# A decoder layer's prologue: the modulation product on TensorE, one transposition of x, four strips

## The edit

The sums over weight slices become matmuls: `cond_m` holds `cond` in one column of each 32-column block and zeros beside it, and slice t goes to the 32 output rows of group t % 4. ScalarE copies the bank, and four matmuls with a column of ones sum the groups and put the result into columns. x is transposed once; its row scale is spread over partitions by a matmul of ones with a diagonal and multiplied in with the gain. Four strips instead of three are accumulated in the prologue, the fourth later than the others, and the last two tiles go strip by strip. GpSimd's and ScalarE's parts of the sums go; the fourth strip's weights use the ring slot of the first, so their load waits for the first strip's split.

```diff
-FRAW, FRING = 2, 4
+FIRST = 4
+COND = 32
...
             load_ada1(0)
             load_first(0)
             load_first(1)
+            load_first(2)
             load_ada1(1)
-            load_first(2)
+            load_first(3)
             load_ada1(2)
             load_ada1(3)
...
-            for t in range(KT):
-                pe.wait_ge(start_taken, KT + 2 + t - 3 if t >= 4 else KT - 3 + t)
-                for i in range(NT):
-                    last = nc.tensor.transpose(banks[t % 4][:, P * i:P * (i + 1)], xr_nat[:, i, P * t:P * (t + 1)], ident[:])
-                last.then_inc(start_turned, 1)
...
             def start_modulation(c):
-                lo, hi = ADA1[c]
-                if c == 1:
-                    pe.wait_ge(pool_acc1_step, KT - 1)
+                if c == 0:
+                    pe.wait_ge(cond_step, 5)
                 else:
-                    pe.wait_ge(acc1_step, KT * max(c, 1))
-                for i in range(2 * (hi - lo)):
-                    at = P * (2 * lo + i)
-                    last = nc.tensor.transpose(start_bank(c)[:, P * i:P * (i + 1)], acc1[:, at:at + P],
-                                               ident[:])
+                    pe.wait_ge(rows_copied, c)
+                for t in range(KT):
+                    if t % 2 == 0:
+                        pe.wait_ge(ada1_in[4 * c + t // 2], 32)
+                    rows = slice(COND * (t % 4), COND * (t % 4 + 1))
+                    last = nc.tensor.matmul(rows_bank[rows, :], cond_m[:, t], ada1_slice(c, t), start=(t < 4), stop=(t >= 4))
+                last.then_inc(rows_done, 1)
+
+            def start_columns(c):
+                pe.wait_ge(rows_copied, c + 1)
+                if c:
+                    pe.wait_ge(mod_step, 2 * c - 1)
+                for i in range(4):
+                    last = nc.tensor.matmul(cols_bank[:, 4 * c + i:4 * c + i + 1], mod_rows[:, c % 2, P * i:P * (i + 1)],
+                                            ones[:, 0:1], start=True, stop=True)
                 last.then_inc(mod1_done, 1)
...
+            def start_tile(t, strips):
+                pe.wait_ge(hh_done, t + 1)
+                for s in strips:
+                    if t == 0:
+                        pe.wait_ge(l_ready, s + 1)
+                    bank = qkv_bank(0, 0, s)
+                    nc.tensor.matmul(bank[:], wl[:, s, t], hh[:, t], start=(t == 0), stop=False)
+                    nc.tensor.matmul(bank[:], wh[:, s, t], hh[:, t], start=False, stop=False)
+                pe.wait_ge(hl_done, t + 1)
+                for s in strips:
+                    last = nc.tensor.matmul(qkv_bank(0, 0, s)[:], wh[:, s, t], hl[:, t], start=False, stop=(t == KT - 1))
...
             start_modulation(0)
-            start_strips((0, 1))
+            pe.wait_ge(diag1_done, NT)
+            nc.tensor.matmul(spread1[:], ones[:], diag1[:], start=True, stop=True).then_inc(spread1_done, 1)
+            start_columns(0)
+            start_tiles((0, 1), range(RING))
             start_modulation(1)
+            start_columns(1)
+            start_tiles((2, 3), range(RING))
+            start_tiles((0, 1, 2, 3), (RING,))
             start_modulation(2)
-            start_strips((2, 3))
+            start_columns(2)
+            start_tiles((4, 5), range(FIRST))
             start_modulation(3)
-            start_strips((4, 5, 6, 7))
+            start_columns(3)
+            for s in range(FIRST):
+                start_tiles((6, 7), (s,))
...
+            def start_norm(c):
+                for t in range(*ADA1[c]):
+                    if t >= 4:
+                        dve.wait_ge(hl_done, t - 3)
+                    nc.vector.scalar_tensor_tensor(xn[:, t % 4], xT[:, t], gain[:, 0, t:t + 1], spread1[:],
+                                                   ALU.mult, ALU.mult).then_inc(xn_done, 1)
+
+            def start_low(c):
+                for t in range(*ADA1[c]):
                     dve.wait_ge(hh_done, t + 1)
+                    nc.vector.scalar_tensor_tensor(hl[:, t], xn[:, t % 4], mod[:, t:t + 1], hh[:, t].bitcast(F32),
+                                                   ALU.add, ALU.subtract).then_inc(hl_done, 1)
...
-            accumulate(0)
+            start_gains(0)
+            start_norm(0)
             split_qkv(0, 0)
-            start_gains(0)
             split_qkv(0, 1)
-            start_tiles(0)
+            start_low(0)
+            split_qkv(0, 2)
...
+            for c in (2, 3):
+                start_gains(c)
+                start_norm(c)
+                start_low(c)
```

More of the change, by code:

```diff
@@ L51 @@
 MOD = 6 * KT
-MIDDLE = (2, 6)
 MOD1 = 2 * KT
@@ L136, in decoder_layer @@
         ada1 = tensor(scope_s, "ada1", [P, 2, KT, D // 2])
-        acc1 = tensor(scope_s, "acc1", [P, MOD1 * P])
         x_nat = tensor(scope_s, "x_nat", [P, NT, D])
-        xr_nat = tensor(scope_s, "xr_nat", [P, NT, D])
-        xr = tensor(scope_s, "xr", [P, KT, T])
+        late = tensor(scope_s, "late", [P, NT, D])
         rows_a = tensor(scope_s, "rows_a", [ROWS_A, P])
         rows_b = tensor(scope_s, "rows_b", [ROWS_B, P])
-        xn = tensor(scope_s, "xn", [P, 2, T])
+        xn = tensor(scope_s, "xn", [P, 4, T])
+        cond_m = tensor(scope_s, "cond_m", [P, KT, COND])
+        mod_rows = tensor(scope_s, "mod_rows", [P, 2, T])
+        diag1 = tensor(scope_s, "diag1", [P, T])
         other = tensor(scope_s, "other", [P, P])
@@ L172, in decoder_layer @@
         proj, score, turn, o_acc = banks[0:2], banks[2:4], banks[4:6], banks[6:8]
+        spread1, rows_bank, cols_bank = banks[5], banks[6], banks[7]
         squares = banks[5]
@@ L182, in decoder_layer @@
         cond_step, mod_step = sem("cond_step"), sem("mod_step")
-        acc1_step, weighted, pool_acc1_step = sem("acc1_step"), sem("weighted"), sem("pool_acc1_step")
+        cond_zero, rows_done, rows_copied = sem("cond_zero"), sem("rows_done"), sem("rows_copied")
         start_turned = sem("start_turned")
@@ L189, in decoder_layer @@
         low_done = [sem("low_done0"), sem("low_done1")]
-        middle_xn, middle_low = sem("middle_xn"), sem("middle_low")
-        pool_xr_done, shifted = sem("pool_xr_done"), sem("shifted")
-        xr_done, diag_done, spread_done = sem("xr_done"), sem("diag_done"), sem("spread_done")
+        shifted = sem("shifted")
+        diag1_done, spread1_done = sem("diag1_done"), sem("spread1_done")
+        diag_done, spread_done = sem("diag_done"), sem("spread_done")
         xn_done = sem("xn_done")
         hh_done, hl_done = sem("hh_done"), sem("hl_done")
-        mod1_done, mod1_taken = sem("mod1_done"), sem("mod1_taken")
+        mod1_done = sem("mod1_done")
         same_done = sem("same_done")
@@ L233, in decoder_layer @@
         HALVES = 2 * STRIPS
-        TURN_V_FIRST = {6: 0, 7: 1, 8: 2}
+        TURN_V_FIRST = {8: 0, 9: 1, 10: 2}
         ADA_READ_FIRST = {4: 0, 5: 1, 6: 2, 7: 3, 12: 4, 13: 5, 14: 6, 15: 7}
@@ L246, in decoder_layer @@
                     [(o, slice(HALF * hf, HALF * (hf + 1))) for hf in range(2) for o in range(OUT_AHEAD, OUT_STRIPS)])
-        def start_bank(c):
-            return banks[(5, 6, 7, 4)[c]]
         BACK_AT = {4: (0,), 5: (1,), 6: (2, 3), 7: (4, 5, 6, 7)}
@@ L257, in out_part @@
             return t[:, m % 4, T * (m // 4):T * (m // 4 + 1)]
[L259 to L267, removed]
         def y_bank(o):
@@ L289, in split_at @@
             if is_first(n) and h < 8:
-                return h // 2 + 3 if h < 6 else None
+                return h // 2 + FIRST if h < 4 else None
             return h // 2 + 2
@@ L300, in ada1_slice @@
                 return ada1[:, c, t]
-            return (x_nat, xr_nat)[c - 2][:, t // 2, D // 2 * (t % 2):D // 2 * (t % 2 + 1)]
+            return (x_nat, late)[c - 2][:, t // 2, D // 2 * (t % 2):D // 2 * (t % 2 + 1)]
         def of_tiles(t, lo, hi):
@@ L392, in load_ada1 @@
                 for t in range(KT):
-                    if c == 2:
-                        sp.wait_ge(xr_done, 2)
-                        sp.wait_ge(pool_xr_done, 2)
+                    if c >= 2 and t == 0:
+                        sp.wait_ge(row_squares, NT)
                         sp.wait_ge(start_turned, KT)
-                    if c == 3:
-                        sp.wait_ge(start_turned, 2 * KT + 1)
                     sp.dma_start(ada1_slice(c, t).rearrange("p (g n) -> p g n", g=2), ada1_src[:, t, :, P * lo:P * hi]
@@ L403, in load_first @@
             def load_first(s):
-                sp.dma_start(raw[:, s], w_qkv[:, :, 2 * GROUPS * D + s * D:2 * GROUPS * D + s * D + P]
-                             ).then_inc(raw_in[s], 16)
+                at = 2 * GROUPS * D + s * D if s < GROUPS else 0
+                if s >= RING:
+                    sp.wait_ge(h_ready, s - RING + 1)
+                    sp.wait_ge(l_ready, s - RING + 1)
+                sp.dma_start(raw[:, s % RING], w_qkv[:, :, at:at + P]).then_inc(raw_in[s % RING], 16)
             load_ada1(0)
@@ L414, in load_strips @@
```

(145 more changed lines are left out.)

## What the kernel has to compute

```python
cond = jax.nn.silu(c)                              # c: (1, 1024)
mod = cond @ w_ada + b_ada                         # w_ada: (1024, 6144), float32
sh1, sc1, g1, sh2, sc2, g2 = jnp.split(mod, 6, axis=-1)
h = rms_norm(x, norm_mix) * (1 + sc1) + sh1        # x: (512, 1024)
qkv = h @ attn_w_in                                # (1024, 9216)
```

## Where the time went without the edit

| what | before |
|---|---|
| three runs | 1020.44, 1021.26, 1022.64 us, median 1021.26 |
| profiled execution, span | 1017.7 us |
| TensorE (PE) busy | 973.8 us, 96% |
| VectorE (DVE) busy | 514.6 us, 51% |
| ScalarE (ACT) busy | 403.3 us, 40% |
| TensorE busy in 0-10, 10-20, ... 50-60 us | 0.51, 9.27, 0.89, 6.10, 7.04, 7.03 us |
| TensorE's granted clock there | 1.00, 1.00, 0.67, 0.67, 0.67, 0.96 |
| TensorE busy in each 10 us from 60 on | 10.00 us, clock 1.00 |

### Profiler output for the unedited kernel

How to read it: one execution, slowest core, us unless ns; L and a number is a source line. 1 busy time by engine, 2 the same in 40 slices (tenths; PEclk the granted TensorE clock), 3 DMA queues, 4 the chain that set the end, 5 groups by cost and what they waited for, 6 DMA issues and landing times.

```text
span 1017.7 us, 14215 instructions
## 1 busy us (share of the span) xinstructions
PE 973.8 (96%) x5008; PEld 784.4 (77%) x5008; DVE 514.6 (51%) x1115; ACT 403.3 (40%) x721; POOL 31.3 (3%) x43
## 2 busy tenths in 40 slices
PE   4589999999999999999999989999999999999996
PEld 3478787887877878878778779888888888888885
DVE  5863663655735646357365557644444444412214
ACT  7433443434435344353443534633333333321212
POOL 3500000000000000000000000100000000000000
PEclk9699999999999999999999999999999999999999
DMA  9746341432324314333232203333333323232212
GB/s 310 210 116 194 112 133 48 125 118 90 95 89 123 124 41 124 124 103 124 62 114 74 62 22 90 100 101 91 95 97 89 102 83 103 83 104 86 99 62 83
DMA packets 151533, 106.94 MB, mean 105 GB/s; under 512 B 3510, under 2 KB 138830, under 8 KB 151502
## 3 DMA queue, kind: packets, MB, share of 16 engines
q1 hardware_dynamic: 151296, 106.45, 34.4%
q10 hardware_dynamic: 206, 0.08, 0.0%
HBM read 104.42 MB, written 2.10 MB: 105 GB/s over the span
## 4 chain that ended last, share of the span: by engine, by line
PE 92%; DVE 5%; ACT 1%; issue 1%; DMA 1%; SPq 0%; DVEq 0%; POOL 0%; ACTq 0%
PE bank L604 13%; PE bank L606 13%; PE bank L605 13%; PE bank L797 8%; PE bank L798 8%; PE bank L799 8%; PE bank L676 4%; PE bank L822 4%; PE bank L821 4%; PE bank L823 4%; PE bank L657 3%; PE bank L628 2%; PE bank L621 1%; DVE acc L1093 1%; PE bank L684 1%; PE bank L686 1%
## 5 line engine op out<-in xcount | busy, mean ns | idle before, releaser
L1131 DVE TENSOR_TENSOR wl<-raw,wh 128x1024 fp32r<-128x1024 f32 x144 | 177.4, 1232 | 305.1 <-ACT wh L883 304.6
L883 ACT ACTIVATE wh<-raw 128x1024 fp32r<-128x1024 f32 x144 | 152.2, 1059 | 200.8 <-PE bank L799 112.9
L604 PE MATMUL bank<-hh,wl 128*128 128x512 f32 x552 | 227.0, 411 | 0.0
L606 PE MATMUL bank<-hl,wh 128*128 128x512 f32 x552 | 218.7, 396 | 0.0
L605 PE MATMUL bank<-hh,wh 128*128 128x512 f32 x552 | 218.3, 395 | 0.0
L799 PE MATMUL bank<-fl,wh 128*128 128x512 f32 x336 | 133.0, 396 | 0.0
L798 PE MATMUL bank<-fh,wh 128*128 128x512 f32 x336 | 133.0, 396 | 0.0
L797 PE MATMUL bank<-fh,wl 128*128 128x512 f32 x336 | 133.0, 396 | 0.0
L604 PEld LDWEIGHTS bank<-hh,wl 128*128 128x128 f32 x552 | 104.1, 189 | 27.8 <-issue 5.7
L606 PEld LDWEIGHTS bank<-hl,wh 128*128 128x128 f32 x552 | 103.9, 188 | 24.7
L605 PEld LDWEIGHTS bank<-hh,wh 128*128 128x128 f32 x552 | 104.1, 189 | 20.7
(11 more groups left out here) (175 smaller groups left out, 1147.7 us busy)
## 6 DMA issues: line engine op xcount, KB each, us to landing
raw<-in_attn_w_in SPq DMA_DIRECT2D x72, 512.0 KB, 3.8
raw<-in_ffn_w_up SPq DMA_DIRECT2D x44, 512.0 KB, 3.8
ada_raw<-in_w_ada SPq DMA_DIRECT2D x16, 1024.0 KB, 5.7
raw<-in_ffn_w_down SPq DMA_DIRECT2D x22, 512.0 KB, 3.3
ada<-in_w_ada SPq DMA_DIRECT2D x16, 256.0 KB, 7.1
raw<-in_attn_w_out SPq DMA_DIRECT2D x8, 512.0 KB, 3.6
x_nat<-in_x SPq DMA_DIRECT2D x4, 512.0 KB, 5.2
x_nat<-in_w_ada SPq DMA_DIRECT2D x8, 256.0 KB, 6.3
```

The lines of the kernel that those rows point to most:

```text
L604: nc.tensor.matmul(bank[:], wl[:, slot, t], xh[:, t], start=(t == 0), stop=False)
L606: last = nc.tensor.matmul(bank[:], wh[:, slot, t], xl[:, t], start=False, stop=(t == KT - 1))
L883: nc.scalar.activation(dst, src, ACT.Copy).then_inc(done, 1)
L1131: nc.vector.tensor_tensor(dst, src, high.bitcast(F32), ALU.subtract).then_inc(done, 1)
```

## Forecast, written ahead of the run

TensorE was taken to bound the kernel once the first strips are accumulated; 26.6 us, 21.4 us of matmuls, 17.1 us of chains and about 2 us of half clock put four strips at 67 us, 2.8 earlier: 1018.5 us, range 1013.5 to 1028.

## On the chip

New time over old: 1.0027, so close to no change.

The kernel takes 1024.16 us (median of 20 runs, 1022.53 to 1025.98) against 1021.47 us before (20 runs, 1018.87 to 1024.94). The ratio is 1.0027, 95% interval 1.0019 to 1.0035: slower by 0.27%. The profiled execution's span is 1021.8 us, 4.1 us more than before; the execution profiled before was one of that kernel's quicker ones (1017.7 us, where its later runs span 1016.9 to 1022.9 us), so the two traces lie further apart than the two medians, which differ by 2.7 us.

What follows compares the result with a forecast made beforehand.

Steps and rivals of the forecast that it cites:

- first projection matmul: Prologue, TensorE: waits until 30.1 us before the change, was to come near 22.5 us after it.
- third strip's low weights: Prologue: expected near 26.6 us, the moment from which the remaining tile matmuls were counted.
- chain of a quarter: Prologue modulation: product, copy, column sums, gains, normalising, high part; 5.7 us with hand-overs, no projection on TensorE meanwhile.
- product of a quarter: Prologue, TensorE: eight float32 products of 512 columns; 1.6 us with column groups side by side (expected), 6.3 us in a row.
- sum for the end of four strips: Prologue: 65.1 us at full clock, plus 2 us or so for half clock, gives 67 us, 2.8 us earlier.
- 92 matmuls: Prologue, TensorE, from the third strip's low weights on: 0.23 us each, 21.4 us.
- the first 14 matmuls only: Start of projection in the prologue: these probably run at half clock, adding 2 us or so.
- the way to the other side: Prologue: clock falls again three times, 12 matmuls each cost 0.2 us more, products doubled; 11 us, 1029 us; slower 0.33.
- the doubling: Prologue, TensorE: the new products take double time at the lower clock, part of the 11 us in the slower case.
- two value turns: Prologue before the change: 0.7 us of the 70.5 us to four strips, taken off because they now come later.
- the mark: Prologue: end of four strips before the change, on equal terms, put at 69.8 us.

## Looking back

### Why the prediction was wrong

The forecast was 1018.5 us, faster; the kernel is slower by 0.27%, 1024.16 against 1021.47 us. The time lies inside the stated range of 1013.5 to 1028 us, but slower, which had been given a chance of 0.33.

**Main cause.** Three of the four modulation quarters stand as serial chains on TensorE, product, copy, column sums, gains, normalising, high part, and in each TensorE projects nothing for 5.7 us, 17.1 us in all. They use up what the earlier start of projection gave, and the lower clock in the tiles behind them makes the loss. With these three quarters' products, copies and column sums left out (their gains then read the first quarter's columns), four strips were done at 48.6 instead of 74.2 us and the kernel took 997.9 us. With all the work kept but two of the three chains issued ahead of tiles that could already run, the strips were done at 64.9 us and it took 1016.5 us, less than the kernel before.

**The balance.** Both kernels do 96 tile matmuls for four strips, 22.4 us at 0.233 us each. The rest, from the two traces:

| us | before | after |
|---|---|---|
| first projection matmul | 30.1 | 22.1 |
| TensorE without projection after it | 12.2 | 20.2 |
| matmuls, at full clock | 22.4 | 22.4 |
| more, because the clock was at its lower level (remainder) | 5.4 | 9.6 |
| four strips done | 70.1 | 74.2 |

The trace before has these rows behind its three waits, and this window of the tiles behind the second, at half the full clock:

```profile
36.80 0.55 PE L588 MATMUL bank<-hh,wl 128*128 128x512 f32 x1 [3.76 <-DVE wl L1131]
...
45.91 0.79 PE L588 MATMUL bank<-hh,wl 128*128 128x512 f32 x1 [0.21 <-POOL hl L521]
...
55.96 0.48 PE L588 MATMUL bank<-hh,wl 128*128 128x512 f32 x1
...
45.90:50.50 4.60, 4.58 (x11) 3.62 (x12) 4.32 (x7) 2.95 (x5) 2.65 (x2) 0.50 0.01 2
```

The 12.2 us are stretches of 4.0, 4.7 and 3.6 us without projection ahead of these rows, with the old transposes in them; the 20.2 us are the three chains and 3.1 us of waits for VectorE's splits and low parts. So by this reckoning 8.0 us of earlier start went into 8.0 us more without projection, and 4.2 us more at the lower clock are the 4.1 us between the traces.

**What held.** The first projection matmul was forecast near 22.5 us and came at 22.1; the third strip's low weights were forecast near 26.6 us and were used from 25.6 on. The chain of a quarter was forecast at 5.7 us and took 5.74, 5.68 and 5.68; the three stood in the sum with 17.1 us, so they are the cause of the time and not of the miss. The product of a quarter was put at 1.6 us if the four 32-column groups run side by side, 6.3 if not; it took 1.92. On this, the Trainium skill, TensorE: Matmul & The Clock Gate, section "Part 3: Packing small matmuls", gives 2.38 times for three column groups of 32; the trace agrees in kind, with 6.3 over 1.92, about 3.3 times, for four, where 6.3 us is an estimate from matmuls of 128 columns.

**The step that failed: the clock.** The sum for the end of four strips added the third strip's start, 92 matmuls, three chains and about 2 us for a lower clock, in the first 14 matmuls only; all else was taken at full clock. That gave 67 us; the strips were done at 74.2. The clock cost 9.6 us, 7.6 more than allowed, which covers the miss of 7.2: some 3.5 in the first two tiles, at 0.50 from 22.0 to 30.4 us, and about 6 in three more stretches, 37.4 to 44.0, 54.4 to 57.8 and 68.0 to 71.4 us, each behind a chain. That the clock falls again three times stood in the forecast as the way to the other side: three times 12 matmuls at 0.2 us more and the products doubled, 11 us in all (its terms, 7.2 and 4.8 us, add up to 12), 1029 us. The falls came, at about 6 us; the doubling did not, since the products ran at 1.00.

**How sure the clock's share is.** With idle matmuls in the waits of the chains, chains as long as before, the clock stayed at 1.00 behind the third and fourth quarter, and their 24 tile matmuls took 5.8 and 6.0 instead of 7.4 and 7.6 us: 3.1 us are shown to be the clock's, by trace. That kernel took 1022.8 us at the median, no clear gain; but three of its ten runs took 1019.0 to 1019.2 us, and none of the changed kernel's twenty less than 1022.5. Behind the second quarter the lower clock is seen but was not isolated: the filled kernel met a wait of 1.86 us for a low part there, and the clock fell in it. The clock of the first two tiles was not tried.

**The fourth strip: open.** With three strips in the prologue instead of four the kernel took 1023.9 us, as with four. But in its trace four strips were done 2.1 us earlier, at 72.2 us, and 1.5 us of that went again in a fall of the clock near 590 us that the changed kernel's trace does not have. From the first projection matmul (22.57 us there) the strips took 2.5 us less: 0.85 us is a wait for the low part of tile 2 that is gone, and the granted clock from 20 to 40 us is 0.75 instead of 0.68. How much of this the fourth strip causes is not shown. It is not needed for the main cause: the kernel that issues two products earlier has four strips too.

**A smaller slip.** The forecast took two value turns off the end of the fourth strip before the change. Only one lies ahead of that end, so the mark was 70.1, not 69.8 us.

### What to carry to other kernels

Here moving a reduction to the engine that sets the end paid only once that engine had other work for the time in which the results travel: the product was issued a stage early, before tiles whose inputs were there already. That order alone was worth 9.3 us to the end of the strips, with not one instruction less. When costing a chain of short matmuls with waits between, price the dense stretch behind it at the lower clock as well, and look for what the trace before already shows of that: here a granted clock of 0.67 in each 10 us from 20 to 50 us.

### What the runs showed of the hardware that was not expected

The clock fell behind chains whose longest wait was 2.04 us. TensorE was busy 3.05 of 5.70 us in them, at a granted clock of 1.00; the level of 1.2 GHz (0.50 in the windows) then came in the middle of dense tiles, 0.4 to 1.4 us after they began. The Trainium skill, TensorE: Matmul & The Clock Gate, "Part 1: The HAM clock gate", has the clock follow how busy the engine has been recently; the traces agree, in that the fall came behind the chains and, with the waits of the third and fourth quarter filled with matmuls, did not come behind those two.

Executions of one and the same kernel differ in such falls. The kernel with its products ahead of the tiles ran 1012.5 to 1013.0 us at a mean granted clock of 0.992, once 1014.3 us at 0.991, and 1016.0 to 1018.5 us at 0.987 to 0.988; the one with idle matmuls 1019.0 to 1019.2 us at 0.994 and 1022.4 to 1024.1 us at 0.990 to 0.991. The kernel before ran 1018.7 to 1019.1 us at 0.988 to 0.989 and up to 1024.7 us at 0.983. The profiled execution with idle matmuls shows one such fall far from the prologue, in the last pair's attention; in this windows row the clock is 0.83:

```profile
590.00:600.00 10.00, 9.69 (x63) 7.57 (x63) 5.31 (x18) 1.20 (x2) 0.00 (x0) 0.83 0.01 2
```

The changed kernel's profiled execution and the one before have 1.00 there. (The table of the time before gives TensorE as busy throughout from 60 us on; that holds up to 560 us, and 580 to 590 us has 7.96 us.) All six traces have a wait of 2.04 or 2.05 us for `probs` at that place, 591.31 us in the changed kernel:

```profile
591.31 1.01 PE L644 MATMUL bank<-ident,probs 128*128 128x128 f32 x6 [2.05 <-DVE probs L1187]
```

Behind it the clock fell in three traces, with the idle matmuls, with the products ahead of the tiles and with three strips, and not in the other three (before, changed, and three quarters' products left out). The stretch from the first matmul of the output projection to the first that sums squares behind it took 55.9 us in the three and 54.4 us in the others: one such fall cost 1.5 us. That is why gains of 2 or 3 us that are plain in the prologue show less in the profiled times; how often a kernel meets this fall was not tried.
